# A hybrid encoder layer on eight cores: each in-projection tile put behind its norm tile, each second-norm tile put into the out-projection loop

## The chip, the cores and the metric

The kernel runs on the 8 cores of one Trainium2 chip. Every core works alone: core i takes sequence i of the prompt group (2048 tokens) and one quarter of a sequence of the sample group (2048 tokens and their neighbours). The time is device microseconds of the slowest core. A core has five engines that each run their own queue of instructions: TensorE (PE, matmuls and transposes into PSUM), VectorE (DVE), ScalarE (ACT), GpSimd (POOL) and SyncE (SP, which here only issues DMAs). They wait for each other by semaphores.

## The reference, cut to what matters

One encoder layer, with the same weights for both groups:

```python
h = rmsnorm(x, norm1_g) * (1 + sc1) + sh1
proj = jnp.einsum('btd,de->bte', h, w_in)              # D = 1024 -> 2048
q, k, v, u = jnp.split(proj, [512, 1024, 1536], axis=-1)
a = neighborhood_attention(rmsnorm(q), rmsnorm(k), v, rpb)   # 8 heads, 8 x 16 window
p = multiscale_pool(u, w_pool, pool_scale)             # windows 2, 4, 8, 16
x = x + g1 * (concat([a, p]) @ w_out)
h = rmsnorm(x, norm2_g) * (1 + sc2) + sh2
up = dwconv3(h @ w_up, conv_w, conv_b)                 # 2 x 2816 channels
gate, val = jnp.split(up, 2, axis=-1)
return x + g2 * ((silu(gate) * val) @ w_down)
```

`sh1, sc1, g1, sh2, sc2, g2` come from a small projection of the conditioning vector at the start.

## The kernel before, in words

After the conditioning projection (to about 110 us) the program goes twice through the same stages, part 0 for the prompt group (16 tiles of 128 tokens) and part 1 for the sample group (22 tiles with the neighbours, of which 17 slots go on after the attention). The stages of a part are:

1. **First norm** (L537 to L551). For each tile t: SP loads `xt`, three buffers; ACT takes the square sum (L512), the square root (L514); DVE the reciprocal (L516); ACT scales the tile to bf16 (L517, `xn`); PE transposes it in eight 128x128 pieces (L524, PSUM bank t % 2); DVE multiplies by the modulation (L547); POOL adds the shift and writes `hT` (L549). Meanwhile POOL's queue has issued the load of `w_in` (L498, eight DMAs).
2. A barrier: every engine waits for everything that was issued. Then SP loads the pooling matrices `mpool` (L554), and **the in-projection of u** runs for all tiles (`inproj_tok`: 8 matmuls of 512 columns, L562, and an ACT copy out of PSUM, L566).
3. **Pooling** (matmuls L585 and L596), then the in-projection of v by the same helper, a barrier, and the attention in four head pairs.
4. A barrier, the load of `w_out` (L835), and **the out-projection loop** (L838 to L859): for each slot s PE does 16 matmuls of 512 columns (`mm_o`, L848), DVE multiplies by the gate (L855), POOL adds it to `x1` (L858).
5. A barrier, then **the second norm** (L892 to L914): the same helper `rms_and_transpose` over `x1`, DVE's multiply at L898, POOL's add at L901 into `h2T`.
6. A barrier, the loads of `w_up` and `w_down`, and the feed-forward loop (L943, L985).

What sets the order is the order of the Python code. `T.op` and `T.dma` append an instruction to the queue of its engine at once, and put waits ahead of it for whatever it reads or overwrites. Such a wait is an instruction of the same queue:

```python
self.engs[eng].wait_ge(self._sem(tok), val)          # L225
```

PE skips only the waits for itself (L220). There is no scheduler behind this: an engine's queue holds the operations as the loops emit them.

Of the kernel before, what the change touches and what calls it, by code (L numbers as in the profile page):

```python
# [9 lines left out]
AF = mybir.ActivationFunctionType  # L10
# [270 lines left out]
def build_nc():  # L281
# [39 lines left out]
    with stack:  # L321
# [137 lines left out]
        for part in range(2):  # L459
# [18 lines left out]
            mpool = abf(133, [60, 128])  # L478
            mixT = [abf(148 + i, [4, 128]) for i in range(2)]
# [26 lines left out]
            def rms_and_transpose(src_ap, src_res, i, sidx):  # L506
                xnb = xn[i % 2]
                xnres = 'xn%d' % (i % 2)
# [3 lines left out]
                T.op('act', lambda: nc.scalar.activation(out=junk, in_=src_ap, func=AF.Square, accum_out=sc),  # L512
                     reads=[src_res], writes=['junk', sres])
# [5 lines left out]
                bk = i % 2  # L519
# [16 lines left out]

            for t in range(NT):  # L537
# [14 lines left out]

            T.barrier()
            T.dma('sp', 'mpool', [lambda: nc.sync.dma_start(out=mpool, in_=mpool_d)],  # L554
                  reads=[], writes=['mpool'] + ['xt%d' % i for i in range(3)] + ['xn0', 'xn1', 'hmul0', 'hmul1', 'junk'])

            def inproj_tok(t, col0, dst_res):
                bk = 2 + (t % 2)

                def mm():  # L560
                    for kc in range(8):
                        ins = nc.tensor.matmul(bank(bk), lhsT=hT[:, kc, t * 128:(t + 1) * 128],  # L562
                                               rhs=win[:, kc, col0:col0 + 512], start=(kc == 0), stop=(kc == 7))
                    return ins
                T.op('pe', mm, reads=['hT%d' % t] + WIN_ALL, writes=['bank%d' % bk])
                T.op('act', lambda: nc.scalar.copy(out=uv[:, t, :], in_=bank(bk)), reads=['bank%d' % bk],  # L566
                     writes=[dst_res])

            for t in range(NT):
                inproj_tok(t, 1536, 'uv%d' % t)  # L570
# [266 lines left out]
            CAT_ALL = None  # L837
            for s in range(NS):  # L838
# [6 lines left out]
                def mm_o():  # L845
                    for half in range(2):
# [5 lines left out]
                T.op('pe', mm_o, reads=['wout'], writes=['bank%d' % bk, 'bank%d' % (bk + 1)])  # L852
# [6 lines left out]
                     reads=[otres, xres], writes=[xres])  # L859
            T.barrier()  # L860

            h2T = abf(68, [8, 2050])
            WU0 = 103.0
            WD0 = 147.0
            wup_u = [abf(WU0 + 4 * j, [8, 256]) for j in range(11)]
# [212 lines left out]
```

How the kernel before makes its waits and increments, by code:

```python
    def _wait(self, eng, tok):  # L216
        if tok is None:
            return
        kind, key, val = tok
        if kind == 'e' and key == 'pe' and eng == 'pe':
            return
        wk = (eng, kind, key)
        if self.waited.get(wk, 0) >= val:
            return
        self.engs[eng].wait_ge(self._sem(tok), val)
        self.waited[wk] = val
# [22 lines left out]
    def op(self, eng, fn, reads=(), writes=()):  # L249
        self.deps(eng, reads, writes)
        ins = fn()
        self.ecnt[eng] += 1
        ins.then_inc(self.esem[eng], 1)
        tok = ('e', eng, self.ecnt[eng])
        self.commit(tok, reads, writes)
        self.nops += 1
# [1 line left out]
    def dma(self, eng, key, fns, reads=(), writes=()):  # L258
        if key not in self.dsem:
            self.dsem[key] = self.stack.enter_context(self.nc.semaphore('d_' + key))
            self.dcnt[key] = 0
        if self.dcnt[key] > 0:
            self._wait(eng, ('d', key, self.dcnt[key]))
        self.deps(eng, reads, writes)
        for fn in fns:
            ins = fn()
            ins.then_inc(self.dsem[key], 16)
            self.dcnt[key] += 16
        tok = ('d', key, self.dcnt[key])
        self.commit(tok, reads, writes)
        return tok
```

## Time and profile before

| | |
|---|---|
| time of the two runs | 2787.44 and 2905.91 us, median 2846.68 |
| the profiled execution's own time | 2778.44 us |
| its span, slowest core (core 3) | 2776.4 us |
| spans of the eight cores | 2743.9 to 2776.4 us |
| busy: PE, DVE, ACT, POOL | 2054.9, 1299.4, 1211.7, 779.1 us |
| mean granted TensorE clock, core 3 | 0.788 of full speed |

The busy times are sums over stages that differ: in the norm stages PE is nearly idle, in the projections it is nearly always busy. So the stage has to be read, not the sum. The granted clock is a share of 2.4 GHz; 0.50 is 1.2 GHz. Times of the trace are microseconds from the start of the span.

### The profile page before, as it was taken

What the parts mean: (1) busy time and instruction counts of PE and PEld (TensorE: products, weight loads), DVE (VectorE), ACT (ScalarE), POOL (GpSimd) and SP (SyncE); (2) the same over time, 40 slices, a digit from 0 to 9 for tenths busy, and PEclk for the clock granted to TensorE, in tenths of its full rate; (3) what the DMA queues carried; (4) which work ended last, traced back from release to release, by engine and by line L of the source; (5) the groups of instructions that cost most, each with busy time, mean ns of one, the idle gap of its engine ahead of it and who ended that gap; (6) DMA issues with size and microseconds to landing.
All of it is one profiled execution on the core that took longest, in us unless ns stands there. A gap on an engine that the chain in (4) does not pass through costs nothing.

```text
span 2776.4 us, 44254 instructions; the slowest of 8 cores (2743.9 to 2776.4 us)
## 1 busy us (share of the span) xinstructions
PE 2054.9 (74%) x11784; PEld 1149.1 (41%) x11784; DVE 1299.4 (47%) x3062; ACT 1211.7 (44%) x2781; POOL 779.1 (28%) x806
## 2 busy tenths in 40 slices
PE   3437888876348998999627788888854379988998
PEld 1124333323235665666313533333322256655665
DVE  0123355542235665666431245655613346656665
ACT  0241577750533443444353167677603334444443
POOL 3230000004453337333341000000035623364333
PEclk8657766658669999999857676566577699999999
DMA  9640000014091009100261000000050640083000
GB/s 136 136 129 1 16 16 16 16 36 117 0 97 29 1 1 108 50 32 32 76 177 37 1 16 16 1 16 16 1 159 1 61 65 1 1 79 71 32 39 32
DMA packets 129727, 129.67 MB, mean 47 GB/s; under 512 B 97730, under 2 KB 98116, under 8 KB 129232
## 3 DMA queue, kind: packets, MB, share of 16 engines
q0 software_dynamic: 110432, 60.04, 17.4%
q1 hardware_dynamic: 19056, 66.78, 7.0%
q8 instruction: 108, 1.77, 0.3%
q14 instruction: 131, 1.07, 0.1%
HBM read 170.06 MB, written 16.78 MB: 67 GB/s over the span
## 4 chain that ended last, share of the span: by engine, by line
PE 55%; issue 12%; DVE 10%; DMA 10%; ACT 8%; POOL 4%; DVEq 1%; ACTq 0%; POOLq 0%; SPq 0%
PE ps L943 14%; PE ps L985 12%; PE ps L778 7%; PE ps L722 7%; PE ps L562 5%; PE ps L848 4%; DVE s_arena L967 3%; ACT s_arena L517 3%; DMA s_arena<-w_down 2%; PE ps L524 2%; DMA s_arena<-w_out 2%; DMA s_arena<-w_ada 2%; DMA s_arena<-rpbG 1%; DVE s_arena L970 1%; PE ps L585 1%
## 5 line engine op out<-in xcount | busy, mean ns | idle before, releaser
L943 PE MATMUL ps<-s_arena 128*128 128x258 bf16 x5632 | 689.6, 276 | 109.0 <-DVE s_arena L970 46.9
L943 PEld LDWEIGHTS ps<-s_arena 128*128 128x128 bf16 x5632 | 532.0, 98 | 268.1 <-issue 190.7
L970 DVE SCALAR_TENSOR_TENSOR s_arena<-ps,s_convw,s_arena 128x256 f32<-128x256 f32 x704 | 340.2, 483 | 74.7 <-DVE s_arena L967 1.8
L985 PE MATMUL ps<-s_arena 128*128 128x512 bf16 x1408 | 321.6, 389 | 64.9 <-POOL s_arena L975 43.5
L967 DVE SCALAR_TENSOR_TENSOR s_arena<-ps,s_convw,s_arena 128x256 f32<-128x256 f32 x704 | 334.2, 475 | 72.8 <-ACT s_arena L952 60.6
L975 POOL TENSOR_TENSOR s_arena<-s_arena 128x256 bf16<-128x256 f32 x352 | 256.4, 730 | 394.7 <-DVE s_arena L970 353.8
L778 PE MATMUL ps<-s_arena 128*128 128x256 bf16 (+3 forms) x808 | 268.6, 335 | 72.5 <-ACT s_arena L759 67.2
L973 ACT ACTIVATE s_arena<-s_arena 128x256 f32<-128x256 f32 x352 | 145.7, 414 | 393.1 <-DVE s_arena L970 392.1
L952 ACT ACTIVATE s_arena<-ps,s_convb,s_convw 128x256 f32<-128x256 f32 x352 | 198.3, 563 | 259.8 <-PE ps L943 259.8
L759 ACT ACTIVATE s_arena<-ps 128x256 bf16<-128x256 f32 (+3 forms) x808 | 235.3, 328 | 153.5 <-DVE ps L739 77.6
L722 PE MATMUL ps<-s_arena 64*128 64x256 bf16 (+3 forms) x808 | 265.7, 332 | 9.0 <-DVE s_arena L647 4.8
L524 PE MATMUL ps<-s_ident,s_arena 128*128 128x128 bf16 x568 | 71.9, 307 | 260.3 <-ACT s_arena L517 260.3
L993 DVE TENSOR_TENSOR s_arena<-ps,s_gate 128x512 f32<-128x512 f32 x128 | 88.5, 691 | 323.2 <-PE ps L985 321.5
L985 PEld LDWEIGHTS ps<-s_arena 128*128 128x128 bf16 x1408 | 138.4, 100 | 241.3 <-issue 89.9
L996 POOL TENSOR_TENSOR s_arena<-s_arena 128x512 f32<-128x512 f32 x128 | 161.7, 1263 | 256.5 <-DVE s_arena L993 253.5
L835 POOL DMA_DIRECT2D s_arena<-w_out x16 | 8.6, 572 | 720.2 <-DVE s_arena L792 720.2
L955 ACT ACTIVATE s_arena<-ps,s_convb,s_convw 128x256 f32<-128x256 f32 x352 | 196.2, 557 | 27.0 <-POOL s_arena L975 27.0
L512 ACT ACTIVATE s_arena<-s_arena 128x1024 bf16<-128x1024 f32 x71 | 74.2, 1045 | 243.6 <-issue 195.4
L625 PE MATMUL ps<-s_arena 128*128 128x512 bf16 (+1 forms) x640 | 160.8, 401 | 20.1 <-DVE s_arena L647 17.8
L778 PEld LDWEIGHTS ps<-s_arena 128*128 128x128 bf16 x808 | 84.5, 105 | 212.6 <-issue 191.1
L524 PEld LDWEIGHTS ps<-s_ident,s_arena 128*128 128x128 bf16 x568 | 55.0, 138 | 279.1 <-issue 279.1
L848 PE MATMUL ps<-s_arena 128*128 128x512 bf16 x528 | 119.0, 390 | 68.1 <-DMA s_arena<-w_out 68.1
(73 smaller groups left out, 2063.1 us busy)
## 6 DMA issues: line engine op xcount, KB each, us to landing
s_arena<-w_up POOLq DMA_DIRECT2D x88, 256.0 KB, 15.2
s_arena<-xs SPq DMA_DIRECT2D x39, 512.0 KB, 9.3
s_arena<-xp SPq DMA_DIRECT2D x32, 512.0 KB, 11.4
s_arena<-w_ada POOLq DMA_DIRECT2D x48, 256.0 KB, 10.8
s_arena<-w_down POOLq DMA_DIRECT2D x44, 256.0 KB, 21.5
s_arena<-w_in POOLq DMA_DIRECT2D x16, 512.0 KB, 25.2
s_arena<-rpbG SPq DMA_DIRECT2D x8, 1024.0 KB, 5.0
yp<-s_arena SPq DMA_DIRECT2D x16, 512.0 KB, 2.6
```

Source lines behind the costliest of these rows:

```text
L524: ins = nc.tensor.transpose(pT[:, kc, :], xnb[:, kc * 128:(kc + 1) * 128], ident[:])
L722: ins = nc.tensor.matmul(bank(bks[j])[:, i0 * 64:i1 * 64], lhsT=kc_[hh * 64:(hh + 1) * 64, kt * 128:(kt + 1) * 128], rhs=qc[hh * 64:(hh + ...
L759: T.op('act', lambda: nc.scalar.activation(out=PT[sbi][:, j * 256 + i0 * 64:j * 256 + i1 * 64], in_=Sv, func=AF.Exp), reads=[bkn, 'S%d_%d' ...
L778: ins = nc.tensor.matmul(O[:, i0 * 64:i1 * 64], lhsT=vaug[:, kt, hh, :], rhs=PT[sbi][:, j * 256 + i0 * 64:j * 256 + i1 * 64], start=first, ...
L848: ins = nc.tensor.matmul(bank(bk + half), lhsT=catT[:, kc, s * 128:(s + 1) * 128], rhs=wout[:, kc, half * 512:(half + 1) * 512], start=(kc ...
L943: ins = nc.tensor.matmul(pbk[:, 0:258], lhsT=wup_u[j][:, kc, which * 128:(which + 1) * 128], rhs=h2T[:, kc, g0:g0 + 258], start=(kc == 0), ...
L952: T.op('act', lambda: nc.scalar.activation(out=cg[st_], in_=pg[:, 1:257], func=AF.Identity, scale=cw[:, chg, 1:2], bias=convb[:, chg:chg + ...
L955: T.op('act', lambda: nc.scalar.activation(out=cv[st_], in_=pv[:, 1:257], func=AF.Identity, scale=cw[:, chv, 1:2], bias=convb[:, chv:chv + ...
L967: T.op('dve', lambda: nc.vector.scalar_tensor_tensor(out=buf, in0=pbk[:, 0:256], scalar=cw[:, ch, 0:1], in1=buf, op0=ALU.mult, op1=ALU.add ...
L970: T.op('dve', lambda: nc.vector.scalar_tensor_tensor(out=buf, in0=pbk[:, 2:258], scalar=cw[:, ch, 2:3], in1=buf, op0=ALU.mult, op1=ALU.add ...
L975: T.op('pool', lambda: nc.gpsimd.tensor_tensor(out=G[:, j, :], in0=cv[st_], in1=sg[st_], op=ALU.mult), reads=['cv%d' % st_, 'sg%d' % st_], ...
L985: ins = nc.tensor.matmul(bank(6 + h2), lhsT=G[:, j, tt * 128:(tt + 1) * 128], rhs=wdn_u[j][:, h2 * 512:(h2 + 1) * 512], start=(j == 0), st ...
```

## The change: what it does, and the diff

Three things are moved, and no arithmetic is added or removed.

- The in-projection of u is emitted inside the first-norm loop, one tile behind it: after the norm of tile t comes `inproj_tok(t - 1)`. The barrier between the two stages is gone.
- The load of `mpool` goes from behind that barrier to the front of the part, ahead of the first `xt` load in SP's queue, into its own memory (159 KB instead of 133 KB in the arena).
- The second norm of slot s is emitted inside the out-projection loop, right behind the add to `x1` of the same slot. It has its own buffers (`xn2`, `junk2`, `hmul2`) and PSUM banks 4 and 5. `h2T` overlaps the start of `catT`, which the resource `catlo` guards. The barrier between the two stages is gone. The loads of `w_up` and `w_down` stay behind the barrier that follows.

```diff
-            mpool = abf(133, [60, 128])
-            mixT = [abf(148 + i, [4, 128]) for i in range(2)]
+            mpool = abf(159, [60, 128])
+            mixT = [abf(174 + i, [4, 128]) for i in range(2)]
...
-            def rms_and_transpose(src_ap, src_res, i, sidx):
+            def rms_and_transpose(src_ap, src_res, i, sidx, bkbase=0, xnl=None, junkb=None, pfx=''):
...
-                bk = i % 2
+                bk = bkbase + i % 2
...
+            T.dma('sp', 'mpool', [lambda: nc.sync.dma_start(out=mpool, in_=mpool_d)], writes=['mpool'])
...
             for t in range(NT):
                 xb = xt[t % 3]
...
                 T.op('pool', lambda: nc.gpsimd.tensor_tensor(out=hT[:, :, t * 128:(t + 1) * 128], in0=hm, in1=s1b,
                                                              op=ALU.add),
                      reads=[hres, 'modF'], writes=['hT%d' % t])
-
-            T.barrier()
-            T.dma('sp', 'mpool', [lambda: nc.sync.dma_start(out=mpool, in_=mpool_d)],
-                  reads=[], writes=['mpool'] + ['xt%d' % i for i in range(3)] + ['xn0', 'xn1', 'hmul0', 'hmul1', 'junk'])
...
-            for t in range(NT):
-                inproj_tok(t, 1536, 'uv%d' % t)
+                if t >= 1:
+                    inproj_tok(t - 1, 1536, 'uv%d' % (t - 1))
+            inproj_tok(NT - 1, 1536, 'uv%d' % (NT - 1))
...
-                T.op('pe', mm_o, reads=['wout'], writes=['bank%d' % bk, 'bank%d' % (bk + 1)])
+                T.op('pe', mm_o, reads=['wout'] + (['catlo'] if s <= 4 else []),
+                     writes=['bank%d' % bk, 'bank%d' % (bk + 1)])
...
                 T.op('pool', lambda: nc.gpsimd.tensor_tensor(out=x1[:, s, :], in0=x1[:, s, :], in1=ot, op=ALU.add),
                      reads=[otres, xres], writes=[xres])
+                pT, bres = rms_and_transpose(x1[:, s, :], xres, s, 8 + s % 8, bkbase=4, xnl=xn2, junkb=junk2, pfx='n2')
+                hm = hmul2[s % 2]
+                hres = 'hmul2_%d' % (s % 2)
+                T.op('dve', lambda: nc.vector.tensor_tensor(out=hm, in0=pT, in1=a2b, op=ALU.mult),
+                     reads=[bres, 'amod'], writes=[hres])
+                if s < 16:
+                    T.op('pool', lambda: nc.gpsimd.tensor_tensor(out=h2T[:, :, 1 + s * 128:1 + (s + 1) * 128], in0=hm,
+                                                                 in1=s2b, op=ALU.add),
+                         reads=[hres, 'modF'], writes=['h2T%d' % s] + (['catlo'] if s >= 11 else []))
...
             T.barrier()
...
-            for s in range(NS):
-                pT, bres = rms_and_transpose(x1[:, s, :], 'x1_%d' % s, s, 8 + s % 8)
...
-            T.barrier()
             for j in range(11):
                 load_up(0, j)
```

How the queues change is seen best on PE. Part 0, first norm and in-projection, PE's queue before (L438 ends the conditioning projection, L524 are the transposes of the norm tiles, 8 for each, L562 the in-projection, 8 for each tile, L585 and L596 the pooling):

```order
L438 MATMUL ps<-s_arena,s_sel 128x512 x4
L524 MATMUL ps<-s_ident,s_arena 128x128 x128
L562 MATMUL ps<-s_arena 128x512 x128
L585 MATMUL ps<-s_arena 128x128 x8
L596 MATMUL ps<-s_arena 128x128 x4
```

and the same place in the changed kernel (L525 the transposes, L545 the in-projection):

```order
L438 MATMUL ps<-s_arena,s_sel 128x512 x4
L525 MATMUL ps<-s_ident,s_arena 128x128 x16
L545 MATMUL ps<-s_arena 128x512 x8
L525 MATMUL ps<-s_ident,s_arena 128x128 x8
L545 MATMUL ps<-s_arena 128x512 x8
L525 MATMUL ps<-s_ident,s_arena 128x128 x8
```

Two norm tiles' transposes stand ahead of the first in-projection tile; from there on they alternate to the end of the loop. On ACT in the changed kernel, the copy of an in-projection tile (L549) stands between the scaling of one norm tile (L518) and the square of the next (L513); in brackets is what an instruction waits for (`e_` is the count of an engine, `d_` a DMA):

```order
L513 ACTIVATE s_arena,s_stat<-s_arena 128x1024 [waits d_xt1]
L515 ACTIVATE s_stat<-s_stat,s_epsb0 128x1 [waits e_act]
L518 ACTIVATE s_arena<-s_arena,s_stat 128x1024 [waits e_dve]
L549 CAST s_arena<-ps 128x512 [waits e_pe]
L513 ACTIVATE s_arena,s_stat<-s_arena 128x1024 [waits d_xt2]
```

In the kernel before, the copies (L566) all stood behind the last tile's scaling. In the out-projection, part 0, PE's queue of the changed kernel reads as follows (L777 ends the attention, L852 is `mm_o`, 16 matmuls for each slot, L525 the second norm's transposes):

```order
L777 MATMUL ps<-s_arena 128x256 [waits e_act] x3
L852 MATMUL ps<-s_arena 128x512 [waits e_act,e_dve,e_pool,d_T2,d_wout]
L852 MATMUL ps<-s_arena 128x512 x15
L525 MATMUL ps<-s_ident,s_arena 128x128 [waits e_act]
L525 MATMUL ps<-s_ident,s_arena 128x128 x7
L852 MATMUL ps<-s_arena 128x512 x16
```

Before, all 256 matmuls of L848 stood ahead of all 128 transposes; now the transposes of slot s stand between the matmuls of slot s and those of slot s + 1.

## Rows read from the trace of the kernel before

**Rows 1.** The page's head: span of the slowest core.

```profile
span 2776.4 us, 44254 instructions; the slowest of 8 cores (2743.9 to 2776.4 us)
```

**Rows 2.** The page, part 4: the chain that ended last, by engine.

```profile
PE 55%; issue 12%; DVE 10%; DMA 10%; ACT 8%; POOL 4%; DVEq 1%; ACTq 0%; POOLq 0%; SPq 0%
```

**Rows 3.** Busy time by stage (window; its length; each engine; clock; DMA; GB/s).

```profile
170.00:190.80 20.80, 4.96 (x40) 3.75 (x39) 6.40 (x9) 9.58 (x16) 9.80 (x6) 0.50 0.17 50
192.20:222.00 29.80, 29.76 (x128) 13.07 (x129) 0.00 (x0) 8.80 (x15) 0.00 (x0) 0.93 0.18 67
646.20:707.80 61.60, 57.58 (x256) 25.47 (x256) 19.59 (x16) 0.00 (x0) 37.47 (x16) 0.96 0.11 45
708.80:779.30 70.50, 16.19 (x128) 12.39 (x128) 20.90 (x34) 41.11 (x65) 30.44 (x16) 0.50 0.00 0
```

**Rows 4.** Timeline, out-projection of part 0: start, length, engine, line [idle before].

```profile
646.21 21.97 PE L848 MATMUL ps<-s_arena 128*128 128x512 bf16 x91 [34.94 <-DMA s_arena<-w_out]
652.45 1.22 DVE L855 TENSOR_TENSOR s_arena<-ps,s_gate 128x1024 f32<-128x1024 f32 x1 [39.48 <-PE ps L848]
653.89 2.35 POOL L858 TENSOR_TENSOR s_arena<-s_arena 128x1024 f32<-128x1024 f32 x1 [35.97 <-DVE s_arena L855]
...
662.60 1.22 DVE L855 TENSOR_TENSOR s_arena<-ps,s_gate 128x1024 f32<-128x1024 f32 x1 [2.23 <-PE ps L848]
...
666.05 1.22 DVE L855 TENSOR_TENSOR s_arena<-ps,s_gate 128x1024 f32<-128x1024 f32 x1 [2.23 <-PE ps L848]
```

**Rows 5.** Timeline, one tile of the first norm, part 0.

```profile
130.98 1.06 ACT L512 ACTIVATE s_arena<-s_arena 128x1024 bf16<-128x1024 f32 x1 [3.21 <-DMA s_arena<-xp]
...
132.93 1.15 ACT L517 ACTIVATE s_arena<-s_arena,s_stat 128x1024 bf16<-128x1024 f32 x1 [0.41 <-DVE s_stat L516]
134.33 1.01 PE L524 MATMUL ps<-s_ident,s_arena 128*128 128x128 bf16 x8 [5.29 <-ACT s_arena L517]
...
135.59 1.22 DVE L547 TENSOR_TENSOR s_arena<-ps,s_amod 128x1024 f32<-128x1024 bf16 x1 [2.81 <-PE ps L524]
...
136.96 1.90 POOL L549 TENSOR_TENSOR s_arena<-s_arena,s_modF 128x1024 bf16<-128x1024 f32 x1 [4.41 <-DVE s_stat L516]
```

**Rows 6.** Timeline, start of the in-projection of u, part 0.

```profile
192.24 7.94 PE L562 MATMUL ps<-s_arena 128*128 128x512 bf16 x26 [4.93 <-issue]
...
195.90 0.59 ACT L566 CAST s_arena<-ps 128x512 bf16<-128x512 f32 x1 [9.85 <-PE ps L562]
```

**Rows 7.** Timeline of PE, first pooling matmuls of part 0 and part 1.

```profile
222.03 0.61 PE L585 MATMUL ps<-s_arena 128*128 128x128 bf16 x8
...
1518.53 0.83 PE L585 MATMUL ps<-s_arena 128*128 128x128 bf16 x12
1520.31 0.38 PE L596 MATMUL ps<-s_arena 128*128 128x128 bf16 x4 [0.94 <-DVE s_arena L592]
1520.53 0.83 PE L585 MATMUL ps<-s_arena 128*128 128x128 bf16 x12
```

**Rows 8.** Timeline, out-projection and second norm: table load, last transposes, start of part 1's.

```profile
710.06 1.28 ACT L514 ACT_TABLE_LOAD   x1
...
774.74 1.01 PE L524 MATMUL ps<-s_ident,s_arena 128*128 128x128 bf16 x8 [3.09 <-ACT s_arena L517]
...
2044.96 5.27 PE L848 MATMUL ps<-s_arena 128*128 128x512 bf16 x12 [33.19 <-DMA s_arena<-w_out]
...
2181.24 1.01 PE L524 MATMUL ps<-s_ident,s_arena 128*128 128x128 bf16 x8 [3.09 <-ACT s_arena L517]
```

**Rows 9.** L498, the loads of w_in: duration of the issues, first and last start, landing.

```profile
L498 POOL DMA_DIRECT2D s_arena<-w_in x16: 533/577/605, 111.0 to 1376.9; - x16
...
DMA to landing us min/median/max: 10.8/25.2/39.3
```

**Rows 10.** L554, the loads of mpool: from issue to landing.

```profile
DMA to landing us min/median/max: 7.2/7.9/8.6
```

**Rows 11.** Timeline of PE: 16 matmuls of 512 columns after 7 us of idleness.

```profile
41.67 5.97 PE L415 MATMUL ps<-s_arena,s_scT 128*2 128x512 bf16 x16 [7.07 <-DMA s_arena<-w_ada]
```

More of the change, by code:

```diff
@@ L535, in build_nc, with inproj_tok, mm @@
             T.op('dve', lambda: nc.vector.memset(epsb[:, 1:2], EPS), writes=['epsb'])
+            T.dma('sp', 'mpool', [lambda: nc.sync.dma_start(out=mpool, in_=mpool_d)], writes=['mpool'])
+            def inproj_tok(t, col0, dst_res):
+                bk = 2 + (t % 2)
+                def mm():
+                    for kc in range(8):
+                        ins = nc.tensor.matmul(bank(bk), lhsT=hT[:, kc, t * 128:(t + 1) * 128],
+                                               rhs=win[:, kc, col0:col0 + 512], start=(kc == 0), stop=(kc == 7))
+                    return ins
+                T.op('pe', mm, reads=['hT%d' % t] + WIN_ALL, writes=['bank%d' % bk])
+                T.op('act', lambda: nc.scalar.copy(out=uv[:, t, :], in_=bank(bk)), reads=['bank%d' % bk],
+                     writes=[dst_res])
             for t in range(NT):
@@ L836, in build_nc @@
                                    for kc in range(8)], writes=['wout', 'vaug'])
-            CAT_ALL = None
+            h2T = abf(68, [8, 2050])
+            xn2 = [abf(141 + 2 * i, [1024]) for i in range(2)]
+            junk2 = abf(145, [1024])
+            hmul2 = [af32(147 + 4 * i, [8, 128]) for i in range(2)]
+            a2b = a2[:, :, b:b + 1].to_broadcast([128, 8, 128])
+            s2b = sh2[:, :, b:b + 1].to_broadcast([128, 8, 128])
             for s in range(NS):
@@ L859, in build_nc @@
                      reads=[otres, xres], writes=[xres])
+                pT, bres = rms_and_transpose(x1[:, s, :], xres, s, 8 + s % 8, bkbase=4, xnl=xn2, junkb=junk2, pfx='n2')
[7 more added lines that the diff above has]
+                         reads=[hres, 'modF'], writes=['h2T%d' % s] + (['catlo'] if s >= 11 else []))
+                else:
+                    s2c = sh2[:, :, b:b + 1]
+                    T.op('pool', lambda: nc.gpsimd.tensor_tensor(out=hm[:, :, 63:65], in0=hm[:, :, 63:65],
+                                                                 in1=s2c.to_broadcast([128, 8, 2]), op=ALU.add),
+                         reads=[hres, 'modF'], writes=[hres])
+                    T.op('pool', lambda: nc.gpsimd.tensor_scalar(out=h2T[:, :, 0:1], in0=hm[:, :, 63:64],
+                                                                 scalar1=halov[:, 0:1], scalar2=None, op0=ALU.mult),
+                         reads=[hres, 'halov'], writes=['h2halo0'])
+                    T.op('pool', lambda: nc.gpsimd.tensor_scalar(out=h2T[:, :, 2049:2050], in0=hm[:, :, 64:65],
+                                                                 scalar1=halov[:, 1:2], scalar2=None, op0=ALU.mult),
+                         reads=[hres, 'halov'], writes=['h2halo1', 'catlo'])
+            if part == 0:
+                T.op('dve', lambda: nc.vector.memset(h2T[:, :, 0:1], 0.0), writes=['h2halo0'])
+                T.op('dve', lambda: nc.vector.memset(h2T[:, :, 2049:2050], 0.0), writes=['h2halo1', 'catlo'])
             T.barrier()
-            h2T = abf(68, [8, 2050])
             WU0 = 103.0
```

43 lines of the change are left out of this document (5 added, 38 removed).

## The prediction, made before the changed kernel ran

> **What bounds the kernel now.** I read the page's head and its chain first: the span is 2776.4 us [rows 1] and PE holds 55% of the chain that ended last, no other engine over 10% [rows 2]. A share over stages with different limits does not price this change, so I went on to the busy times by stage [rows 3]. In the first norm (170 to 190.8 us) and the second norm (708.8 to 779.3) PE is busy for under a quarter of the time at a granted clock of 0.50; in the two projections behind and ahead of them it is busy for nearly all of it, at 0.93 and 0.96. So the norms are bound by something that is not PE, the projections by PE, and to lay one over the other looks like a gain. Whether it is one depends on the order in each queue, so last I read the timelines for what hands over to what: an out-projection tile [rows 4], a norm tile [rows 5], an in-projection tile [rows 6].
>
> The point to see is in the pooling [rows 7]: PE finishes the matmuls of L585, stands idle for 0.94 us until DVE has copied their result, runs the L596 matmuls that needed it, and only then the L585 matmuls of the next tile, whose inputs had been ready all along. A PE instruction that waits holds up all that stands behind it. PE's queue of the changed kernel has the transposes of slot s between the out-projection of slot s and that of slot s + 1. Those transposes need the whole chain of slot s, so **the next out-projection tile begins only when that chain has ended**. What was a stream becomes a round trip.
>
> The Trainium skill says the same of the hardware ("TensorE: Matmul & The Clock Gate", Part 2): weight loads may be pulled ahead, but the matmuls themselves stay in program order. By it the change loses the overlap it is built for; the idle 0.94 us of the pooling agrees, and a sum with free reordering is the first rival below.
>
> **The second norm in the out-projection loop.** One round, from the first matmul of slot s to that of slot s + 1:
>
> - Out-projection, first matmul to DVE's start: 652.45 - 646.21 = 6.24 us [rows 4]. This tile began after idleness, and so will each one now. In the stream, two DVE starts lie 666.05 - 662.60 = 3.45 us apart; that is 16 matmuls at the higher clock.
> - DVE's start to POOL's start: 1.44 us; POOL's add: 2.35 us [rows 4]; POOL to ACT: 0.22 us, taken from the hand-over from DVE to POOL in the same rows (653.89 less 652.45 + 1.22).
> - ACT's square to ACT's scaling, with DVE's reciprocal between: 132.93 - 130.98 = 1.95 us; scaling to transposes: 1.40 us; transposes: 1.01 us [rows 5].
>
> Sum: 6.24 + 1.44 + 2.35 + 0.22 + 1.95 + 1.40 + 1.01 = 14.61 us. DVE's second multiply (1.22) and POOL's second add (1.90, both [rows 5]) come after the transposes and lie beside the next tile's matmuls; they cost nothing as long as those take 6 us.
>
> Part 0 has 16 such rounds and one load of ACT's table (1.28, [rows 8]): 235.0 us. Before, the same stretch went from 646.21 to the end of the last transposes, 774.74 + 1.01: 129.5 us [rows 4, 8]. **Plus 105.5 us.** Part 1 has 17 rounds: 249.7 against 2182.25 - 2044.96 = 137.3 [rows 8]. **Plus 112.4 us.** The barriers that go lie inside the stretches of before, so they are counted. What follows (last add, barrier, loads of w_up) is as it was, and the loads of w_out ahead of it too.
>
> **The in-projection in the first-norm loop.** PE's order is now transposes of tile t, then in-projection of tile t - 1; ACT's is scaling of t, then the copy of t - 1, then the square of t + 1. So the square of the next tile waits for the copy, the copy for the matmuls, the matmuls for the transposes ahead of them. One round: scaling to transposes 1.40, transposes 1.01 [rows 5], in-projection to copy 195.90 - 192.24 = 3.66, copy 0.59 [rows 6], square to scaling 1.95 [rows 5]: **8.61 us** a tile, where the norm alone took 20.8 / 5 = 4.16 us (40 transposes are five tiles, [rows 3]).
>
> The first round can't start before all of w_in is there, which the in-projection needs and the norm did not. POOL issues eight loads, 0.577 us each, from 111.0 us on, the last at about 115.0; the longest landing is 39.3 us [rows 9], so I put it at 154.3 us in part 0, and in part 1, where the last issue is at 1376.9, at 1416.2. Before, nine or ten norm tiles ran in that time; now ACT stops after the second. The load of mpool moves ahead of the first xt load in SP's queue and shares this stretch. Alone it takes at most 8.6 us [rows 10], so its cost lies between 0 and 8.6 us a part; I take 0, because ACT's stop keeps several xt loads out of the same stretch.
>
> Part 0: in-projection tile 14 starts at 154.3 + 14 x 8.61 = 274.8. Tile 15 still waits for its DVE and POOL steps (0.25 + 1.37 + 1.90 + 0.22, [rows 5]) and takes 3.66 less 0.25: 7.2 us more. The pooling then starts at 282.0, against 222.03 [rows 7]: **plus 60.0 us**. Part 1 has 22 tiles: 1416.2 + 20 x 8.61 + 7.2 = 1595.6 against 1518.53 [rows 7]: **plus 77.1 us**. The u copies cost nothing beside the round; the barrier that goes is inside the stretch.
>
> **Sum.** 105.5 + 112.4 + 60.0 + 77.1 = 355 us on an execution of 2778.4 us: 3133. That execution is 9 us under the faster of the two runs and 68 under their median, so 3142 on the scale of the faster run; I say 3140.
>
> **The clock, the one open size.** The matmuls of a round come after idleness of 8 us (out-projection) and 4 us (first norm). No stage of before has these rhythms. Bounds: at the higher clock throughout, 3.45 + 0.25 in place of 6.24 gives 12.07 us a round, and half of 3.45 plus 0.25 = 1.98 in place of 3.66 gives 6.93; at the lower throughout (3.41 us for 8 matmuls), 7.1 us in place of 6.24, 15.4 a round. Nearest is a burst of 16 such matmuls after 7.07 us idle: 5.97 us [rows 11], which with 0.25 is the 6.22 that I took. For the shorter one I take the low clock, as at 192.24, where PE had idled 4.93 us [rows 6].
>
> One thing could shift it: the round's transposes come right ahead of the matmuls. In the norm stages they ran for 70 us at 0.50 without the clock ever rising [rows 3]. The skill's same page, Part 4, says that the clock gate does not count transposes as activity as it does matmuls. If it did count them, the clock would rise 1.01 us earlier; 2.4 matmuls at 0.216 instead of 0.427 us save 0.5 us on 33 rounds, 17 us in all, and 3123 would stand in place of 3140.
>
> **Rivals.**
> - *PE runs ahead, and the overlap works* (faster). Were the matmuls of slot s + 1 to pass the waiting transposes, POOL's 2.35 + 1.90 and its hand-over, 4.5 us, would set the round: 16 x 4.5 + 14 = 86 us in place of 129.5, 17 x 4.5 + 14 = 90 in place of 137.3; the in-projection would hide in the norm's 4.16 us, less 27 and 39 us. Together 156 to 163 us less: about 2625. It decides in one place, whether a waiting PE instruction lets later ones pass; the rows of the pooling are against it. The skill's advice to interleave regimes with different busiest engines ("Perfetto Trace Analysis", Optimization Strategy) would lead one to expect it. 4%.
> - *The round trip stands, but the clock stays high*: 34 rounds of the first norm save 1.68 each, 33 of the second 2.54: 141 us less, 3000. For it speaks that bursts come regularly; against it the 6.24 and 5.97 us that 16 matmuls took after idleness [rows 4, 11]. 9%.
> - *Only the second loop costs*: if x loads and w_in so bound the first norm that its rounds cost nothing, 3005. The rows against it: from 170 us on, the DMA share is 0.17 [rows 3]. 2%.
> - *It does not do what it says*: the orders of PE and ACT show that it does; 1%, and then about 2790.
>
> **How the numbers follow.** The forecast, 3140, has 84%. Its own bounds: lower clock throughout plus 28, mpool in full plus 17, and up to 68 if the time is a median like the one of before: 3255. Downwards the transposes and an earlier w_in take off 30, a clock that is high in a part of the rounds up to another 70: 3040. The range 3040 to 3255 leaves out the rivals and a bit of the forecast's own ends. A measurement of this kernel can tell about 2% from no change, 57 us; every case but the first and the last rival is slower by far more: faster 0.04, within 2% 0.02, slower 0.94.
>
> **What would show it.** In the profile after, out-projection matmuls in groups of 16 that start some 14.6 us apart, with PE idle for about 8 us before each group of transposes and ACT's scaling named as what it waited for; in the first norm, groups 8.6 us apart, the first at 150 to 160 us; the pooling starting near 280 us; the mean granted clock falling from 0.79, since hundreds of microseconds are added at low clock. The prediction is wrong if an out-projection group starts before the transposes of the slot before it have run, or if the groups are under 10 us apart.

## The result, and the profile after

The changed kernel is **slower: 3086.15 us, the median of 11 runs, against 2821.62 us, the median of 10 runs of the kernel before on the same chip**. The ratio is 1.1066, 95% interval [1.1017, 1.1114]; its runs lie far above the 2% that can be told. In some runs of either kernel the cores of one die are granted a lower clock and take longer; medians here are of all runs, ratios and their intervals of the runs without that. The forecast was 3140 in a range of 3040 to 3255. The profiled execution took 3081.24 us. The head of its page and the engine shares of the chain that ended last:

```profile
span 3079.2 us, 44186 instructions; the slowest of 8 cores (3051.0 to 3079.2 us)
...
PE 52%; ACT 11%; DMA 10%; DVE 10%; issue 9%; POOL 6%; DVEq 1%; ACTq 0%; POOLq 0%; SPq 0%
```

The span grew by 302.8 us over [rows 1]. PE's share of the chain fell only from 55% to 52% [rows 2], so the chain alone would not tell what happened. The page's groups do. A group line ends with the idle time of the engine just before it, and what ended most of that:

```profile
L525 PE MATMUL ps<-s_ident,s_arena 128*128 128x128 bf16 x568 | 71.6, 306 | 435.0 <-ACT s_arena L518 435.0
...
L513 ACT ACTIVATE s_arena<-s_arena 128x1024 bf16<-128x1024 f32 x71 | 75.2, 1059 | 460.9 <-POOL s_arena L863 407.6
```

PE stands idle for 435.0 us ahead of the transposes, for ACT's scaling (L518). The kernel before has 260.3 us in the same group, whose line there is L524. ACT in turn stands idle for 460.9 us ahead of the squares (L513), 407.6 of them for POOL's residual add (L863), the last step of the out-projection. Each engine waits for the other side of one loop. One round of the second loop, from the timeline (start, duration, engine, line, operation; in brackets the idle time ahead and who ended it):

```profile
887.22 1.01 PE L525 MATMUL ps<-s_ident,s_arena 128*128 128x128 bf16 x8 [7.46 <-ACT s_arena L518]
...
888.02 5.39 PE L852 MATMUL ps<-s_arena 128*128 128x512 bf16 x16
...
893.66 1.23 DVE L860 TENSOR_TENSOR s_arena<-ps,s_gate 128x1024 f32<-128x1024 f32 x1 [3.60 <-PE ps L852]
895.09 2.34 POOL L863 TENSOR_TENSOR s_arena<-s_arena 128x1024 f32<-128x1024 f32 x1 [2.93 <-DVE s_arena L860]
897.52 1.06 ACT L513 ACTIVATE s_arena<-s_arena 128x1024 bf16<-128x1024 f32 x1 [10.55 <-POOL s_arena L863]
...
899.47 1.15 ACT L518 ACTIVATE s_arena<-s_arena,s_stat 128x1024 bf16<-128x1024 f32 x1 [0.41 <-DVE s_stat L517]
...
900.87 1.01 PE L525 MATMUL ps<-s_ident,s_arena 128*128 128x128 bf16 x8 [7.46 <-ACT s_arena L518]
```

From transposes to transposes: 900.87 - 887.22 = **13.65 us**, one step behind the other; only the second norm's multiply and add lie beside the matmuls. In the stream before, a tile took 3.45 us [rows 4]. The first loop, from the first in-projection tile of part 0 to the pooling:

```profile
155.53 3.57 PE L545 MATMUL ps<-s_arena 128*128 128x512 bf16 x8 [16.35 <-DMA s_arena<-w_in]
...
162.97 1.01 PE L525 MATMUL ps<-s_ident,s_arena 128*128 128x128 bf16 x8 [3.87 <-ACT s_arena L518]
...
163.78 3.62 PE L545 MATMUL ps<-s_arena 128*128 128x512 bf16 x8
...
167.49 0.59 ACT L549 CAST s_arena<-ps 128x512 bf16<-128x512 f32 x1 [4.76 <-PE ps L545]
167.97 1.06 ACT L513 ACTIVATE s_arena<-s_arena 128x1024 bf16<-128x1024 f32 x1
...
169.87 1.15 ACT L518 ACTIVATE s_arena<-s_arena,s_stat 128x1024 bf16<-128x1024 f32 x1 [0.36 <-DVE s_stat L517]
...
171.26 0.93 PE L525 MATMUL ps<-s_ident,s_arena 128*128 128x128 bf16 x8 [3.87 <-ACT s_arena L518]
...
274.12 0.61 PE L584 MATMUL ps<-s_arena 128*128 128x128 bf16 x8
```

PE first waits for w_in, then goes round with ACT: transposes, in-projection, copy, square, scaling, transposes. The pooling starts at 274.12, where it began at 222.03 [rows 7]. The stages of both loops in a table (busy time and instructions of each engine, PE's granted clock, DMA share, GB/s), first loop and second loop of part 0:

```profile
155.50:274.10 118.60, 63.23 (x240) 27.83 (x241) 19.44 (x28) 43.66 (x71) 26.59 (x14) 0.65 0.17 49
...
697.40:915.50 218.10, 97.39 (x384) 43.75 (x384) 40.57 (x47) 42.77 (x65) 65.92 (x31) 0.75 0.04 14
```

Against [rows 3], stages that were either PE's at a clock of 0.93 to 0.96, or the norm's at 0.50, became stages in which PE is busy about half of the time, at 0.65 and 0.75.

Where the 302.8 us lie. Both second loops, from their first matmul to the end of the last transposes, took 218.1 and 232.3 us in place of 129.5 and 137.3: +88.5 and +95.0. Both first stages, from the part's first load in SP's queue (xt before, mpool after) to the first pooling matmul, took 161.3 and 208.0 us (112.80 to 274.12 and 1518.94 to 1726.93) in place of 111.6 and 145.8: +49.7 and +62.2. That is 295.4. Of the other 7.4, which lie between these stretches, 2.4 stand ahead of the first load.

### The profile page after: what moved, and what is told of

It reads as the page before. It is cut to its first block, busy times and chain, and to the rows that moved or that the text cites. A ratio compares the mean times of both kernels' runs of the same rounds, so it can differ in the third digit from the quotient of the medians.

```text
span 3079.2 us, 44186 instructions; the slowest of 8 cores (3051.0 to 3079.2 us)
## 1 busy us (share of the span) xinstructions
PE 2149.9 (70%) x11784; PEld 1171.8 (38%) x11784; DVE 1305.4 (42%) x3062; ACT 1215.0 (39%) x2781; POOL 779.0 (25%) x806
## 4 chain that ended last, share of the span: by engine, by line
PE 52%; ACT 11%; DMA 10%; DVE 10%; issue 9%; POOL 6%; DVEq 1%; ACTq 0%; POOLq 0%; SPq 0%
PE ps L943 12%; PE ps L985 10%; PE ps L777 6%; PE ps L721 6%; PE ps L545 6%; PE ps L852 5%; DVE s_arena L967 3%; ACT s_arena L513 3%; ACT s_arena L518 3%; POOL s_arena L863 3%; DMA s_arena<-w_in 2%; DMA s_arena<-w_down 2%; PE ps L525 2%; DMA s_arena<-w_ada 2%; DMA s_arena<-w_out 2%
## 5 line engine op out<-in xcount | busy, mean ns | idle before, releaser
L943 PEld LDWEIGHTS ps<-s_arena 128*128 128x128 bf16 x5632 | 533.0, 98 | 272.7 <-issue 194.1
L525 PE MATMUL ps<-s_ident,s_arena 128*128 128x128 bf16 x568 | 71.6, 306 | 435.0 <-ACT s_arena L518 435.0
L985 PE MATMUL ps<-s_arena 128*128 128x512 bf16 x1408 | 321.5, 389 | 65.0 <-POOL s_arena L975 43.7
L777 PE MATMUL ps<-s_arena 128*128 128x256 bf16 (+3 forms) x808 | 268.5, 335 | 74.4 <-ACT s_arena L758 68.7
L513 ACT ACTIVATE s_arena<-s_arena 128x1024 bf16<-128x1024 f32 x71 | 75.2, 1059 | 460.9 <-POOL s_arena L863 407.6
L525 PEld LDWEIGHTS ps<-s_ident,s_arena 128*128 128x128 bf16 x568 | 54.7, 138 | 477.6 <-issue 477.6
L985 PEld LDWEIGHTS ps<-s_arena 128*128 128x128 bf16 x1408 | 138.4, 100 | 241.3 <-issue 90.0
L993 DVE TENSOR_TENSOR s_arena<-ps,s_gate 128x512 f32<-128x512 f32 x128 | 88.5, 692 | 324.7 <-PE ps L985 322.9
L852 PE MATMUL ps<-s_arena 128*128 128x512 bf16 x528 | 175.2, 505 | 66.6 <-DMA s_arena<-w_out 66.6
L545 PE MATMUL ps<-s_arena 128*128 128x512 bf16 x600 | 193.5, 492 | 33.8 <-DMA s_arena<-w_in 32.3
L549 ACT CAST s_arena<-ps 128x512 bf16<-128x512 f32 x75 | 44.0, 586 | 337.2 <-PE ps L545 337.2
```

The costliest lines, as they stand in the source:

```text
L777: ins = nc.tensor.matmul(O[:, i0 * 64:i1 * 64], lhsT=vaug[:, kt, hh, :], rhs=PT[sbi][:, j * 256 + i0 * 64:j * 256 + i1 * 64], start=first, ...
L852: ins = nc.tensor.matmul(bank(bk + half), lhsT=catT[:, kc, s * 128:(s + 1) * 128], rhs=wout[:, kc, half * 512:(half + 1) * 512], start=(kc ...
L943: ins = nc.tensor.matmul(pbk[:, 0:258], lhsT=wup_u[j][:, kc, which * 128:(which + 1) * 128], rhs=h2T[:, kc, g0:g0 + 258], start=(kc == 0), ...
L985: ins = nc.tensor.matmul(bank(6 + h2), lhsT=G[:, j, tt * 128:(tt + 1) * 128], rhs=wdn_u[j][:, h2 * 512:(h2 + 1) * 512], start=(j == 0), st ...
```

## The experiments

In the text below, the second loop is given as its stretch in part 0 and part 1 (129.5 and 137.3 us before, 218.1 and 232.3 after), the first stage as the time from its first load in SP's queue to the pooling (111.6 and 145.8 before, 161.3 and 208.0 after). The ratios are to the kernel before, run beside the experiment. Theory: both loops lose because one slot's transposes stand in PE's queue behind a chain that starts with the matmuls just ahead of them. Main rivals: the low clock is the cause, or the new transfers are.

**Only the second loop changed** (e4): the first stage taken from the kernel before.

```diff
-            T.dma('sp', 'mpool', [lambda: nc.sync.dma_start(out=mpool, in_=mpool_d)], writes=['mpool'])
...
-                if t >= 1:
-                    inproj_tok(t - 1, 1536, 'uv%d' % (t - 1))
-            inproj_tok(NT - 1, 1536, 'uv%d' % (NT - 1))
+
+            T.barrier()
...
+            for t in range(NT):
+                inproj_tok(t, 1536, 'uv%d' % t)
```

> The second loop as in the changed kernel, the first norm, its barrier, the load of mpool and the in-projection as in the kernel before. Theory (the two loops cost apart from each other, as the stretches of the trace say: 88.5 + 95.0 us the second, 49.7 + 62.2 the first): 2778 + 183 = 2962 us, that is 3079 - 112 = 2967. Rival (one of them pushes cost into later stages, through the clock or late loads): off that by more than 20 us.

One run, 2997.82 us, set by cores 4 to 7 at a granted clock of 0.759 to 0.773. Cores 0 to 3, at 0.785 to 0.790, have a median span of 2962.6 us and a longest of 2967.9. That is the expectation. Second loop 220.2 and 232.1; pooling of part 0 at 222.14, as before. The losses of the two loops add up; neither causes the other's.

**mpool loaded behind the third xt load** (e8):

```diff
-            T.dma('sp', 'mpool', [lambda: nc.sync.dma_start(out=mpool, in_=mpool_d)], writes=['mpool'])
             for t in range(NT):
...
+                if t == 2:
+                    T.dma('sp', 'mpool', [lambda: nc.sync.dma_start(out=mpool, in_=mpool_d)], writes=['mpool'])
```

> The changed kernel with the load of mpool behind the third xt load instead of ahead of the first. Its cost was put between 0 and 8.6 us a part and taken as 0. If 0: the first in-projection tile starts 40 to 44 us after the first load as before, and the run takes 3070 to 3090 us. If the whole 8.6 us: 17 us less, about 3063 us, the first in-projection tile 8 us earlier.

One run, 3086.19 us. The first in-projection tile starts 41.95 and 42.5 us after the first load in SP's queue, against 42.7 and 40.8 in the change. The early load of mpool costs nothing that can be seen.

**Filler matmuls** (e3: 20, e9: 30, behind each out-projection tile, into an unused bank, so that PE is not idle in the chain):

```diff
...
+                def filler():
+                    for n_ in range(20):
+                        ins = nc.tensor.matmul(bank(6), lhsT=wout[:, 0, 0:128], rhs=wout[:, 1, 0:512],
+                                               start=True, stop=True)
+                    return ins
+                T.op('pe', filler, reads=['wout'], writes=['bank6'])
```

> Behind each out-projection group PE runs 20 more matmuls of 512 columns into a PSUM bank that nobody reads; the result is the same. They lie in the 7.5 us in which PE waits. Theory (the chain is the cost, the low clock only a part of it): the clock stays high, the group takes 3.5 instead of 5.4 us, the round falls from 13.65 to 11.6 us, 33 x 2.0 = 66 us less, about 3013 us. Rival (the low clock is the main cause): the round falls under 8 us, below 2900 us. If the fillers run at the low clock, they take 8.5 us, more than the wait, and the run gets longer by about 30 us.

e3 took 3051.95 us (one run), not the 3013 forecast; second loop 208.0 and 219.4. PE still waited 3.15 us for ACT ahead of the transposes, and most groups behind that took 5.0 to 5.3 us, with rounds of 13.2. Three groups took 3.62, and their rounds were 11.5 us. So the run had not done what it was to do, and e9 put in ten more.

> As the run with 20 filler matmuls behind each out-projection group, now 30: 6.5 us of the 7.6 us that PE waits, so that hardly a gap is left in which the clock can fall. Theory (the chain is the cost): the group takes 3.5 us, the round is 3.45 + 0.25 for it and 8.1 for the rest of the chain, 11.5 us against 13.65 and against 13.0 with 20 fillers; 33 x 2.1 = 70 us less than the changed kernel, about 3010 us. Rival (the low clock is the main cause): under 2900 us.

The timeline of e9, PE's part of one round and the next transposes:

```profile
822.67 0.61 PE L525 MATMUL ps<-s_ident,s_arena 128*128 128x128 bf16 x8 [0.99 <-ACT s_arena L518]
...
823.12 3.62 PE L852 MATMUL ps<-s_arena 128*128 128x512 bf16 x16
...
826.57 6.64 PE L861 MATMUL ps<-s_arena 128*128 128x512 bf16 x30
...
834.20 0.61 PE L525 MATMUL ps<-s_ident,s_arena 128*128 128x128 bf16 x8 [0.99 <-ACT s_arena L518]
```

Two runs, 3083.74 and 3023.98 us; cores 0 to 3 took 2992.6 to 3021.6 us in the first and 2974.5 to 3022.0 in the second, which is the one read here. In it the second loop of part 0 had a clock of 0.98, from its third round on every group took 3.62 us and a round 11.5 to 11.8, and the loops took 189.4 and 201.2: 29 and 31 us less than in the change, 60 in all. The clock explains that much; what is left, 60 and 64 us more than before with TensorE at a granted clock of 0.98, is the chain. The rival that named the clock as the main cause wanted a time under 2900 and is refuted.

**Transposes issued twice** (e7):

```diff
-                    for kc in range(8):
+                    for kc in list(range(8)) * (2 if pfx else 1):
```

> The changed kernel with the eight transposes of a slot in the second loop issued twice, into the same place. If transposes count for TensorE's clock as matmuls do, the clock rises about 0.85 us earlier in the group behind them: the group falls from 5.4 to about 4.9 us, and the round of 13.65 us grows by 0.85 - 0.5 = 0.3 us: 12 us in all, 3090 us. If they do not count, the group keeps its 5.4 us and the round grows by the whole 0.85 us: 28 us in all, 3107 us.

One run, 3084.98 us, loops 222.1 and 233.2 (the first rounds of a loop, before the group settles at 4.53, differ). PE's timeline in e7:

```profile
871.33 1.87 PE L525 MATMUL ps<-s_ident,s_arena 128*128 128x128 bf16 x16 [7.46 <-ACT s_arena L518]
872.99 4.53 PE L852 MATMUL ps<-s_arena 128*128 128x512 bf16 x16
884.98 1.87 PE L525 MATMUL ps<-s_ident,s_arena 128*128 128x128 bf16 x16 [7.46 <-ACT s_arena L518]
```

The eight added transposes put the matmuls 0.86 us later (872.99 - 871.33 against 888.02 - 887.22), and the group became 0.86 us shorter (4.53 against 5.39): the round is 13.65 us to the hundredth, once it has settled. The granted clock shows where the group was shortened: in the change it is 0.50 until 891.5 and 0.89 in the half microsecond behind that, in e7 0.50 until 874.5 and 0.66 in the half microsecond behind. An estimate from these shares puts the rise 4.4 us after the first transpose in the change and 3.5 us in e7, 0.9 us earlier in the round. Neither expectation came: the group fell by more than the 0.5 us worked out for transposes that count, and the settled round did not grow. So transposes may count as activity, or something else sets the moment of the rise. The run does not tell these apart.

**The second norm two slots behind** (e1), so that the chain of slot s should lie beside two out-projection tiles:

```diff
+            def norm2(s):
+                pT, bres = rms_and_transpose(x1[:, s, :], 'x1_%d' % s, s, 8 + s % 8, bkbase=4, xnl=xn2, junkb=junk2, pfx='n2')
...
             for s in range(NS):
...
-                pT, bres = rms_and_transpose(x1[:, s, :], xres, s, 8 + s % 8, bkbase=4, xnl=xn2, junkb=junk2, pfx='n2')
...
+                if s >= 2:
+                    norm2(s - 2)
+            for s in range(NS - 2, NS):
+                norm2(s)
```

> The second norm of slot s is emitted two slots later in the same loop; nothing else differs from the changed kernel. Theory (a waiting PE instruction holds up the next slot's matmuls): the chain of a slot is now covered by two slots of matmuls, the round falls from 13.65 us to what POOL's two adds set, 2.34 + 1.90 and a hand-over, 4.5 to 5 us; part 0's stretch falls from 218 to about 90 us, part 1's from 232 to about 95, and the run from 3079 to about 2815 us. Rival (the engines get in each other's way when the two stages share them, or the low clock is the cause): order does not matter, the round stays above 10 us and the run above 2980 us.

2909.29 us (median of 4), ratio 1.0435 [1.0400, 1.0471]: two thirds of what was expected (the span fell from 3079.2 to 2908.3 us, by 171 of 264). The loops took 139.2 and 145.2, a round some 8.7 us (139.2 / 16) in place of 4.5 to 5. The theory had lacked something, and the timeline of e1 shows it:

```profile
751.37 5.30 PE L874 MATMUL ps<-s_arena 128*128 128x512 bf16 x16
...
751.80 0.30 ACT L515 ACTIVATE s_stat<-s_stat,s_epsb 128x1 f32<-128x1 f32 x1
...
756.92 1.22 DVE L882 TENSOR_TENSOR s_arena<-ps,s_gate 128x1024 f32<-128x1024 f32 x1 [3.92 <-PE ps L874]
758.06 0.15 DVE L517 RECIPROCAL s_stat<-s_stat 128x1 f32<-128x1 f32 x1
...
758.36 1.15 ACT L518 ACTIVATE s_arena<-s_arena,s_stat 128x1024 bf16<-128x1024 f32 x1 [6.26 <-DVE s_stat L517]
...
759.77 1.01 PE L525 MATMUL ps<-s_ident,s_arena 128*128 128x128 bf16 x8 [3.09 <-ACT s_arena L518]
...
760.57 6.12 PE L874 MATMUL ps<-s_arena 128*128 128x512 bf16 x16
```

The root (L515) that feeds the reciprocal was done at 752.10, 6 us ahead of it. But the reciprocal stands in DVE's queue behind the gate multiply (L882) of the newer slot, and that waits for PE. So: matmuls of s, gate multiply of s, reciprocal of s - 2, scaling of s - 2, transposes of s - 2, matmuls of s + 1. The ring over POOL is open; a **second ring, over DVE's queue**, has taken its place. ACT's scaling waits 189.9 us for the reciprocal in e1, 27.8 in the change:

```profile
L518 ACT ACTIVATE s_arena<-s_arena,s_stat 128x1024 bf16<-128x1024 f32 x71 | 81.5, 1148 | 189.9 <-DVE s_stat L517 189.9
...
L518 ACT ACTIVATE s_arena<-s_arena,s_stat 128x1024 bf16<-128x1024 f32 x71 | 81.6, 1149 | 27.8 <-DVE s_stat L517 27.8
```

**The second norm three slots behind, ahead of the tile** (e5): the same function at the head of the slot, not at its end.

```diff
...
             for s in range(NS):
+                if s >= 3:
+                    norm2(s - 3)
                 t = g.qtiles[s]
...
+            for s in range(NS - 3, NS):
+                norm2(s)
```

> Second loop again: the second norm of slot s - 3 is emitted ahead of slot s, so that on DVE its reciprocal stands ahead of the gate multiply of slot s, not behind it as in the run with two slots behind. Theory (what is left there of the round, 8.8 us, is a second ring over DVE's queue: reciprocal behind multiply, multiply behind matmuls, matmuls behind transposes, transposes behind the scaling that needs the reciprocal): the ring is open, PE does 16 matmuls and 8 transposes without a wait, 3.5 + 0.6 us, POOL's two adds 4.25 us; the round falls to 4.3 to 5 us, part 0's stretch from 141 to about 88 us, the run from 2909 to about 2810 us. Rival (8.8 us is what the engines need when they share the loop, at a clock that keeps falling): no more than 20 us less.

2921.70 us (median of 4), ratio 1.0467 [1.0423, 1.0511]; loops 134.6 and 152.1; ACT's scaling waits 192.2 us for the reciprocal. A miss: behind the gate multiply of s comes now the reciprocal of s - 2 from the next slot's head, ahead of the matmuls of s + 1 on PE. Read round, the orders are those of e1; only the place where the loop body begins has moved.

**The second norm split** (e10): behind tile s, first the scaling, transposes, multiply and add of s - 2 (norm2_b), then the square, root and reciprocal of s - 1 (norm2_a), so that no reciprocal stands between a gate multiply and the scaling that needs it.

```diff
...
+                if s >= 2:
+                    norm2_b(s - 2)
+                if s >= 1:
+                    norm2_a(s - 1)
+            norm2_b(NS - 2)
+            norm2_a(NS - 1)
+            norm2_b(NS - 1)
```

> Second loop: square, root and reciprocal of slot s - 1 and scaling, transposes, multiply and add of slot s - 2 are emitted behind slot s. The runs with two slots behind and three ahead had the same cyclic order on DVE (multiply of one slot, reciprocal of another, whose transposes stand ahead of the next matmuls), so the ring was turned, not opened. Theory: now the reciprocal is a whole slot ahead of the transposes, no ring is left, PE works without a wait; round 4.3 to 5 us, part 0's stretch about 88 us instead of 134 to 141, part 1's about 93, the run about 2805 us, 105 less than those two. Rival (sharing of the engines sets 8.8 us): 2890 to 2920 us.

2798.15 us (median of 10), ratio 0.9989 [0.9949, 1.0029], as forecast; the loops took **76.7 and 81.3 us**, the first stages what they took in the change. The timeline of e10, one round on PE and POOL:

```profile
736.28 0.61 PE L528 MATMUL ps<-s_ident,s_arena 128*128 128x128 bf16 x8
736.60 1.91 POOL L855 TENSOR_TENSOR s_arena<-s_arena,s_modF 128x1024 bf16<-128x1024 f32 x1
...
736.73 3.62 PE L880 MATMUL ps<-s_arena 128*128 128x512 bf16 x16
...
738.46 2.36 POOL L891 TENSOR_TENSOR s_arena<-s_arena 128x1024 f32<-128x1024 f32 x1
...
740.67 0.61 PE L528 MATMUL ps<-s_ident,s_arena 128*128 128x128 bf16 x8 [0.32 <-ACT s_arena L521]
740.77 1.91 POOL L855 TENSOR_TENSOR s_arena<-s_arena,s_modF 128x1024 bf16<-128x1024 f32 x1
```

A round is 740.77 - 736.60 = 4.17 us. POOL's two adds stand back to back with no idle time between them: POOL is the bound now, and PE's group is at the higher clock again.

**The in-projection's copy one tile later** (e2), which opens the ring of the first loop on ACT; inproj_tok now hands the copy back as a function, and it is called behind the next tile's matmuls:

```diff
-                    inproj_tok(t - 1, 1536, 'uv%d' % (t - 1))
+                    new = inproj_tok(t - 1, 1536, 'uv%d' % (t - 1), late=True)
+                    if held:
+                        held.pop()()
+                    held.append(new)
...
```

> Only ACT's order in the first loop differs from the changed kernel: the copy of an in-projection tile is emitted one tile later, so that it no longer stands right behind the matmuls that it waits for; PE's order is the same. Theory (ring over two queues: square behind copy, copy behind matmuls, matmuls behind transposes, transposes behind scaling): the ring is open, the round falls from 8.1 us to PE's own 0.8 + 3.5, about 4.5 us; 14 and 20 rounds save 50 and 72 us, about 2955 us. Rival (PE's order alone makes the round, as in the second loop): no change, 3065 to 3095 us.

2936.07 us (one run), near the 2955 expected. First stages 100.9 and 121.7 us in place of 161.3 and 208.0, and already 11 and 24 us less than in the kernel before. The timeline of e2:

```profile
176.22 0.61 PE L525 MATMUL ps<-s_ident,s_arena 128*128 128x128 bf16 x8 [1.13 <-ACT s_arena L518]
...
176.85 1.89 PE L545 MATMUL ps<-s_arena 128*128 128x512 bf16 x8
...
179.52 0.57 ACT L551 CAST s_arena<-ps 128x512 bf16<-128x512 f32 x1
...
179.86 0.61 PE L525 MATMUL ps<-s_ident,s_arena 128*128 128x128 bf16 x8 [1.13 <-ACT s_arena L518]
```

The copy no longer waits, the square follows it at once, and a round is 179.86 - 176.22 = 3.64 us in place of 8.07 (the mean of part 0). The 4.5 us expected had the matmuls at the lower clock; they took 1.89 us.

**Both loops pulled apart** (e6): e5's second loop, and in the first the in-projection nine tiles behind its norm, its copy one later, mpool's load further back (behind that of xt for t = 12).

```diff
-            T.dma('sp', 'mpool', [lambda: nc.sync.dma_start(out=mpool, in_=mpool_d)], writes=['mpool'])
...
+                if t == 12:
+                    T.dma('sp', 'mpool', [lambda: nc.sync.dma_start(out=mpool, in_=mpool_d)], writes=['mpool'])
...
-                if t >= 1:
-                    inproj_tok(t - 1, 1536, 'uv%d' % (t - 1))
-            inproj_tok(NT - 1, 1536, 'uv%d' % (NT - 1))
+                if t >= 9:
+                    new = inproj_tok(t - 9, 1536, 'uv%d' % (t - 9), late=True)
+                    if held:
+                        held.pop()()
+                    held.append(new)
...
```

> Both loops apart: the second norm three slots ahead in the queue as in the run beside it; the in-projection nine tiles behind its norm tile, so that w_in has landed when PE comes to it, its copy one tile later; the load of mpool behind the xt load of tile 11. Theory: the first stretch of part 0 ends at about 200 us, not 222 as in the kernel before, that of part 1 at 107 instead of 146 us; the second takes 88 + 3 instead of 133.6 and 93 instead of 140: 22 + 38 + 43 + 47 = 150 us less than the kernel before, about 2630 us. Rival (the overlap has nothing to give, since PE, ACT and POOL share it): within 40 us of the kernel before.

2765.29 us (median of 8), ratio 0.9901 [0.9868, 0.9933], about 1% under the kernel before, not the 2630 us expected. The first stages took 91.5 and 112.5 us, 20 and 33 less than before. The second loop is that of e5, with the ring over DVE, and took 141.7 and 152.6, not the 91 and 93 expected; that is where the expected gain stayed.

**Both loops, the second one split** (e11): e10's second loop with e6's first. Against e6:

```diff
-                if s >= 3:
-                    norm2(s - 3)
...
+                if s >= 2:
+                    norm2_b(s - 2)
+                if s >= 1:
+                    norm2_a(s - 1)
...
```

> The same second loop, with the first loop of the run that put both apart (in-projection nine tiles behind, its copy one later, mpool behind tile 11). Theory: that run's 2765 us less the 105 us of the second loop, about 2655 us, 0.95 of the kernel before. Rival: as in the run beside it, no gain in the second loop, 2750 to 2770 us.

**2628.25 us (median of 6), ratio 0.9391 [0.9327, 0.9456]: it beats both kernels.** The head of its page:

```profile
span 2623.0 us, 44160 instructions; the slowest of 8 cores (2585.3 to 2623.0 us)
```

First stages 91.7 and 113.4, second loops 76.7 and 80.3: less than before by 20 + 32 + 53 + 57 = 162 us; the profiled executions, 2778.44 and 2625.05, differ by 153. The same idea as the change, the same work, other places in the queues.

## Why the prediction was right, point by point

**The mechanism is the one predicted.** Matmuls of slot s + 1 never start ahead of the transposes of slot s, and the waits stand where they were foretold: PE for ACT's scaling (7.46 us a round), ACT's square for POOL. One sign came only weakly: the mean granted clock fell from 0.788 to no lower than 0.780. The Trainium skill's rule that matmuls stay in program order ("TensorE: Matmul & The Clock Gate", Part 2) agrees: in all rounds read here, change and experiments, PE went on only when the transposes at the head of its queue had run.

**The second loop: right in kind, 34 us too dear.** The sum said 14.61 us a round and 105.5 + 112.4; it is 13.65 and 88.5 + 95.0. Three terms of the sum were mis-sized. From the first matmul to DVE's start it takes 893.66 - 888.02 = 5.64 us in place of 6.24. From the transposes' start to the first matmul it is 0.80, not the 1.01 of the eight transposes. And from POOL's end to ACT's square 0.09, not 0.22. Together 0.60 + 0.21 + 0.13 = 0.94 of the 0.96. Over 33 rounds that is 32 us.

**The first stage: right in kind, 25 us too dear.** 8.07 us a round in place of 8.61, over the 14 + 20 rounds 18 us. More than half of that, 0.32 us a round, was in the hand-overs: the round from 162.97 to 171.26, shown above, takes 8.29 us with its group at the lower clock. In it the first matmul follows the transposes' start by 0.81 in place of 1.01, the square the copy's start by 0.48 in place of 0.59, and the scaling the square by 1.90 in place of 1.95. The other 0.22 us is the group of eight matmuls, which was taken at the lower clock throughout. PE's timeline of three rounds in a row shows that it is not:

```profile
228.21 3.62 PE L545 MATMUL ps<-s_arena 128*128 128x512 bf16 x8
...
236.51 3.45 PE L545 MATMUL ps<-s_arena 128*128 128x512 bf16 x8
...
244.63 2.81 PE L545 MATMUL ps<-s_arena 128*128 128x512 bf16 x8
```

The clock rises within some of the groups, and rounds of 8.3 and 8.1 us alternate with one of 7.5. The wait from the first xt load to the first in-projection tile was 42.7 and 40.8 in place of 43.9 and 43.5, the tail 5.6 in place of 7.2; together 7 us. The chain is the one of the prediction: square behind copy, copy behind matmuls, matmuls behind transposes. e2 shows it, since taking the copy alone out of it brings 3.64 us.

**Taken together**, the sum of 355 us was 295.4, and 7.4 us came elsewhere, so that 3133 became 3081.24 on the profiled execution. The two mis-sizings, less what came elsewhere, are why the measured median lies 54 us under the forecast.

**The clock** was left as the open size, and about half of the 52 us lies there: 0.60 us on 33 rounds and 0.22 us on 34, 27 us; most of the rest is in the hand-overs. The nearest row, 5.97 us for a group of 16 after 7.07 us of idleness [rows 11], stood for a round that has 5.39. The prediction named a term that would do this: transposes that count as activity, 0.5 us a round. It weighed the Trainium skill's statement that the clock gate does not count them as it does matmuls ("TensorE: Matmul & The Clock Gate", Part 4), and took none off. What came, 0.58 us, is about the size of the term left out, but e7 does not confirm it, and the first group of the loop argues for caution. In PE's timelines of the change and of e7:

```profile
697.46 5.08 PE L852 MATMUL ps<-s_arena 128*128 128x512 bf16 x16 [34.56 <-DMA s_arena<-w_out]
...
692.09 6.19 PE L852 MATMUL ps<-s_arena 128*128 128x512 bf16 x16 [34.48 <-DMA s_arena<-w_out]
```

Both ran after over 34 us of idleness with no transposes ahead, as did the 5.97 of [rows 11] after 7.07, and they took 5.08 and 6.19. So the moment of the rise varies by more than the term in question, and whether transposes count stays open.

**The rivals.** That PE runs ahead: no group did. That the clock stays high: in the change it did not (0.75 and 0.65), and e9, which made it so in the second loop, gave rounds of 11.53 us, near the 12.07 worked out for it. That only the second loop costs: e4, in which it alone is changed, has a median span of 2962.6 us on cores 0 to 3, where the change has 3070.7, so the first stage costs about 108 us, by its two stretches 112. mpool: taken as 0, and e8 shows 0.

**What the prediction did not see** is that the ring it described for the second loop is one of two. It named PE's queue. Moving the norm two or three slots behind opens the path over POOL, and the same shape shows in DVE's queue (e1, e5). The time at which the overlap would work had been put at 4.5 us a round, bounded by POOL; e10, with both rings of that loop open, has 4.17. The gain that the rival promised is there, at 162 us in these stretches (156 to 163 worked out), but only in e11, whose queues are in another order. The Trainium skill's advice that regimes with different busiest engines can gain by being interleaved ("Perfetto Trace Analysis", Optimization Strategy) is borne out by e11, ratio 0.9391, and by the same measure not by the change, 1.1066.

## What to carry to other kernels

Before two stages are laid into one loop, write down for each engine the cyclic order of its instructions and follow the waits round: a path that comes back to its start within one slot makes the round as long as the sum of its steps, whichever engine is idle. Where a stage is moved behind by some slots, check this on every engine that both stages use, since the small instruction behind a big waiting one (here a reciprocal of 0.15 us behind a gate multiply) closes the ring again. Split the stage at that instruction, and lag each half by as much as its chain needs.

## What the runs showed of the hardware that was not expected

- Sixteen transposes in place of eight ahead of an out-projection group left the settled round at 13.65 us: the group fell from 5.39 to 4.53.
- With 20 fillers PE idled 3.15 us a round, and most groups behind that took 5.0 to 5.3 us; with 30 it idled 0.99 us and the groups took 3.62, at a granted clock of 0.98 over the loop. In e3, groups of 5.3 us stood right behind transposes that still ran at the higher clock (8 in 0.61 us), so the clock fell only within the group, when PE was at work again (in one of them the granted clock is 1.00 over the transposes to 721.79 and 0.61 over the 2.2 us behind). Matmuls whose result nobody reads made the changed kernel faster, by 57 us between the profiled runs (3081.24 and 3023.98).
- In e2 the in-projection's matmuls run at the higher clock (8 in 1.89 us) with PE idle for 1.13 us in every 3.64; over 155 to 215 us its granted clock is 0.93. In the change, with 3.87 us idle in every 8.07, it is 0.65.
